# A merged two-block transformer kernel: routing, end and memory attention reordered, and filler products on TensorE while it waits

### What is the reference?

```python
def first_block(...):
    for i in range(DEPTH):
        x = x + (dsa_moba_mixer if i % 2 == 0 else nsa_mixer)(rms_norm(x, norm_mix[i]), ...)
        x = x + memory_cross_attention(rms_norm(x, norm_mem[i]), rms_norm(mem, norm_mem_src[i]), ...)
        x = x + swiglu(rms_norm(x, norm_ffn[i]), ffn_w_in[i], ffn_w_out[i])
...
def hier_moe(h, rg_w, rg_b, re_w, re_b, e_gate, e_up, e_down):
    b_, s_, d_ = h.shape
    xt = h.reshape(b_ * s_, d_)
    g_logits = (xt @ rg_w + rg_b).astype(jnp.float32)
    g_prob = jax.nn.softmax(g_logits, axis=-1)
    p_top, g_idx = lax.top_k(g_prob, 1)
    e_logits = (xt @ re_w + re_b).astype(jnp.float32).reshape(-1, N_GROUPS, EXP_PER_GROUP)
    sel = jnp.take_along_axis(e_logits, g_idx[:, :, None], axis=1)[:, 0]
    v, e_idx = lax.top_k(sel, TOP_K)
    w2 = jax.nn.softmax(v, axis=-1) * p_top
    ids = g_idx * EXP_PER_GROUP + e_idx
    comb = jnp.einsum('tk,tke->te', w2, jax.nn.one_hot(ids, N_EXP, dtype=jnp.float32)).astype(h.dtype)
    y = jnp.zeros_like(xt)
    for e in range(N_EXP):
        he = jax.nn.silu(xt @ e_gate[e]) * (xt @ e_up[e])
        y = y + comb[:, e:e + 1] * (he @ e_down[e])
    return y.reshape(b_, s_, d_)
...
    x = x + hier_moe(rms_norm_2(x, norm2_g[l]), ...)
    return rms_norm_2(x, norm_f_g)
```

### Which lines change?

In the routing, squares for the row scale are taken per half, ahead of the last transposes, and the first step of the inverse root too; one split of VectorE is left out of the wait for counts, and the second and third stand on either side of the first half of the gathered rows. TensorE runs 20, 7 and 4 products into a bank that nobody reads before its waits for the counts, the ranks and the gather. The choice of the overflow experts and their weights moves from VectorE (during expert 4) to GpSimd. The weights of the slots are taken between the two halves of expert 0, and the hidden values of each expert are split ahead of the second half of its down weights. At the end the last down product finishes one half of the output before the other, and scatter, addition, squares, scaling and stores go by halves, with one block of tokens scaled by GpSimd and ScalarE. In memory attention, GpSimd computes the scales of the second pair of query heads, and VectorE scales the first head's probabilities. The inverse root has two instructions less at its start; some splits of weights stand elsewhere.

```diff
+            def mem_q_scales(l):
+                by_token = lambda v: v.rearrange("p (c h) -> p c h", c=C)
+                pool.wait_ge(flag("heads_squared"), HEADS_SQUARED.index(f"memq{l}b") + 1)
+                step(pool.tensor_tensor(by_token(q_sum), by_token(q_sum), half_scale2[:, :].unsqueeze(2).broadcast_to([P, C, 2]), ALU.mult))
+                step(pool.tensor_scalar(q_sum, q_sum, -0.5 / P, -0.5 * EPS, ALU.mult, ALU.add))
+                step(pool.tensor_scalar(q_y.bitcast(I32), q_sum.bitcast(I32), -0.5, SEED, ALU.mult, ALU.add))
+                for _ in range(3):
+                    step(pool.tensor_tensor(q_t, q_y, q_y, ALU.mult))
+                    step(pool.tensor_tensor(q_u, q_t, q_sum, ALU.mult))
+                    step(pool.tensor_scalar(q_u, q_u, 1.5, None, ALU.add))
+                    step(pool.tensor_tensor(q_y, q_y, q_u, ALU.mult))
+                pool.tensor_tensor(mem_q_scale[:, :, 2:4], by_token(q_y), half_scale[:, :].unsqueeze(2).broadcast_to([P, C, 2]),
+                                   ALU.mult).then_inc(flag("mem_q_scaled"), 1)
...
             scale_probs(items0(), L[0]["heads"])
-            scale_probs(items_mem(0), L[0]["mheads"])
+            mem_q_scales(0)
+            scale_probs(items_mem(0), L[0]["mheads"], 1)
...
@@ ScalarE, experts
                         if n == 0:
                             slot_weights(0)
+                            expert_hi(E.up(1))
+                            expert_tanh(0)
...
                     if n:
                         expert_hi(E.down(n - 1))
+                        expert_hidden(n - 1)
                         if n < N_RUN:
-                            expert_hidden(n - 1)
                             expert_tanh(n)
                         if i == 3:
                             picks(g)
                         expert_hi(E.down(n - 1) + 1)
-                expert_hidden(N_RUN - 1)
-                group_out(N_GRP)
+                act.wait_ge(flag("first_half_out"), 1)
+                act.activation(YHI[:, 0:512], y_bank(N_GRP, 0)[:, :], ACT.Copy).then_inc(y_hi, 1)
+                act.wait_ge(unit_used, E.down(N_RUN - 1) + 2)
+                act.activation(YHI[:, 512:D], y_bank(N_GRP, 1)[:, :], ACT.Copy).then_inc(y_hi, 1)
...
@@ ScalarE, the end
-            act.wait_ge(scatter_added, 4 * (N_GRP + 1))
-            squares(x, "final")
+            for n in range(2):
+                for c in range(C):
+                    act.wait_ge(scatter_added, 4 * N_GRP + 2 * n + c + 1)
+                    part = zv(2048, D)[:, c, 512 * n:512 * n + 512]
+                    ins = act.activation(part, x[:, c, 512 * n:512 * n + 512], ACT.Square, accum_out=sumsq[:, 2 * n + c:2 * n + c + 1])
+            ins.then_inc(flag("rows_squared"), 1)
+            act.wait_ge(flag("final_gained"), 2)
+            act.wait_ge(flag("rows_scaled"), ROWS_SCALED.index("final") + 1)
+            for n in range(2):
+                half = XN[:, 0, 512 * n:512 * n + 512]
+                act.activation(half, half, ACT.Copy, scale=row_scale[:, 0:1]).then_inc(flag("out_ready0"), 1)
...
@@ VectorE, inverse root
-                step(dve.tensor_scalar(m, m, 1.0 / d, EPS, ALU.mult, ALU.add))
-                step(dve.tensor_scalar(s_bits[:, first:first + n], m.bitcast(I32), 1, None, ALU.logical_shift_right))
-                step(dve.tensor_scalar(y.bitcast(I32), s_bits[:, first:first + n], -1.0, 1597463007.0, ALU.mult, ALU.add))
-                dve.tensor_scalar(m, m, -0.5, None, ALU.mult)
+                step(dve.tensor_scalar(m, m, -0.5 / d, -0.5 * EPS, ALU.mult, ALU.add))
+                step(dve.tensor_scalar(y.bitcast(I32), m.bitcast(I32), -0.5, SEED, ALU.mult, ALU.add))
...
@@ VectorE, memory attention
+                        if t == 2:
+                            weigh(1)
+                            dve.wait_ge(flag("mem_q_scaled"), l + 1)
...
                     if t == 1:
-                        mem_q_norm(l, 1)
-                    if t == 4:
-                        split_to(first_out)
+                        weigh(0)
+                        for m in range(2):
+                            pm = run.prob[0][:, T * m:T * m + T]
+                            ins = dve.tensor_tensor(pm, pm, item_inv[:, m:m + 1].broadcast_to([P, T]), ALU.mult)
+                        ins.then_inc(prob_scaled, 1)
...
@@ VectorE, routing
             product(N["out"][1:2], None)
+            dve.wait_ge(flag("rows_squared"), ROWS_SQUARED.index("moe") + 1)
+            step(dve.tensor_tensor(sumsq[:, 0:C], sumsq[:, 0:C], sumsq[:, C:2 * C], ALU.add))
+            column_rsqrt(C, (row_scale,), range(1))
             to_t(N["h2turn"], range(2, 4), gain_of(G_N2), ahi, alo)
-            iota = rt[:, 3, :, :]
-            for e in range(N_EXP):
-                ins = dve.memset(iota[:, :, e:e + 1], float(e - N_EXP))
-            step(ins)
-            row_scales("moe")
+            column_rsqrt(C, (row_scale,), range(1, 3))
...
-            expert_lo(E.base)
             dve.wait_ge(flag("moe_prepared"), 2)
             dve.wait_ge(flag("counted"), 1)
...
-            expert_lo(E.base + 1)
+            expert_lo(E.base)
...
             pick_slots(0)
             step(dve.tensor_tensor(totals, totals, TB[0][:, 36:40], ALU.add))
+            expert_lo(E.base + 1)
+            group_rows(0, (0,))
             expert_lo(E.base + 2)
-            group_rows(0)
+            group_rows(0, (1,))
...
@@ TensorE, routing
+            def keep_clock(n):
+                for i in range(n):
+                    pe.matmul(G[2][:, :], ahi[:, i % KC, 0:P], bhi[:, 0:2, :].rearrange("p k t -> p (k t)"), start=True, stop=True)
+
             def rank_tokens():
 
+                keep_clock(20)
                 pe.wait_ge(flag("to_count"), 1)
                 for c in range(C):
                     ins = pe.matmul(TB[0][:, 16:32], ones, HOT12[:, c, :], start=c == 0, stop=c == 1)
                 ins.then_inc(flag("counted"), 1)
+                keep_clock(7)
                 pe.wait_ge(flag("to_count"), 2)
...
             rank_tokens()
+            keep_clock(4)
             group_rows(0)
...
@@ TensorE, experts and end
+                    last = n == N_RUN - 1 and h == 1
+                    for r, m in ((0, 0), (1, 0), (0, 1), (1, 1)) if last else ((0, 0), (0, 1), (1, 0), (1, 1)):
...
+                        if last and (r, m) == (1, 0):
+                            ins.then_inc(flag("first_half_out"), 1)
...
                 if n:
                     expert_turn(n - 1)
+                else:
+                    slot_weights(0)
...
-                else:
-                    slot_weights(0)
...
-            for c in range(C):
-                scatter(N_GRP, c, (y_bank(N_GRP + 1, 0), y_bank(N_GRP + 1, 1)) if c == 0 else TB)
+            pe.wait_ge(picks_out, N_GRP + 1)
+            for n in range(2):
+                pe.wait_ge(y_lo, 2 * N_GRP + n + 1)
+                for c in range(C):
+                    pe.matmul(last_bank(c, n)[:, :], PICK_T[:, P * c:P * c + P], YHI[:, 512 * n:512 * n + 512], start=True, stop=False)
+                    pe.matmul(last_bank(c, n)[:, :], PICK_T[:, P * c:P * c + P], YLO[:, 512 * n:512 * n + 512], start=False, stop=True
+                              ).then_inc(scattered, 1)
```

More of the change, by code:

```diff
@@ L49 @@
 UNIT = 2048
+ROWS_SQUARED = ("mix0", "mem0", "memq0", "ffn0", "mix1", "memq1", "ffn1", "mix2", "moe", "final")
+ROWS_SCALED = ("mix0", "ffn0", "mix1", "ffn1", "mix2", "moe", "final")
+HEADS_SQUARED = ("a", "bq", "bk", "mk0", "memq0", "memq0b", "keys", "q0", "q1", "mk1", "memq1", "memq1b")
+SEED = 1597463007.0 - 2.0 ** 30 - 2.0 ** 22
 EPS = 1e-6
@@ L284, in build @@
         mem_scale = sb("mem_scale", [P, C])
+        q_sum, q_y, q_t, q_u = (sb(n, [P, 2 * C])[:, :] for n in ("q_sum", "q_y", "q_t", "q_u"))
         s_bits = sb("s_bits", [P, 64], I32)
@@ L756, in _, with scale_probs @@
             ins.then_inc(flag("masks_ready"), 1)
-            def scale_probs(items, run):
+            def mem_q_scales(l):
[11 more added lines that the diff above has]
+                                   ALU.mult).then_inc(flag("mem_q_scaled"), 1)
+            def scale_probs(items, run, first=0):
                 for t, it in enumerate(items):
+                    if t < first:
+                        continue
                     p_ = run.prob[(run.first + t) % 4]
@@ L868, in _, with add_up @@
                 for m in range(PER_GRP):
-                    ins = pool.memset(turn_to[:, j, m:m + 1], float((m + 1 + j) % PER_GRP))
-            ins.then_inc(flag("moe_prepared"), 1)
+                    pool.memset(turn_to[:, j, m:m + 1], float((m + 1 + j) % PER_GRP))
+            for g in range(N_GRP):
+                ins = pool.memset(first_of[:, g:g + 1], float(PER_GRP * g))
+            step(ins)
+            pool.memset(over_g, 0.0).then_inc(flag("moe_prepared"), 1)
+            def add_up(out_, parts):
+                step(pool.tensor_tensor(out_, parts[0], parts[1], ALU.add))
```

(111 more changed lines are left out.)

109 lines of the change are left out of this document (53 added, 56 removed).

### Where does the old version spend its time?

The page is one execution under the profiler, slowest core; times in us unless marked ns, Lnnn a source line. Parts: engine busy times, 40 slices in busy tenths (PEclk is TensorE's granted clock), DMA queues, the critical chain, the costliest instruction groups (busy, mean ns, idle before and its releaser), DMA issues.

```text
span 1445.3 us, 18193 instructions
## 1 busy us (share of the span) xinstructions
PE 1324.1 (92%) x6691; PEld 1090.8 (75%) x6691; DVE 1014.2 (70%) x1608; ACT 746.4 (52%) x927; POOL 157.7 (11%) x263
## 2 busy tenths in 40 slices
PE   6999788999999988879999998998769999999994
PEld 5876577888878866767888876786568788888883
DVE  5967576655565765676555558787568898989894
ACT  5654544443435356445434343483427676767672
POOL 0741201000000435020000000410200000000000
PEclk9999899999999979899999999999969999999997
DMA  8451133665565300335665644445549798989870
GB/s 275 170 175 59 59 117 117 204 194 183 191 181 164 110 1 2 111 118 167 197 194 178 202 155 156 145 148 178 230 146 356 284 361 320 364 314 362 317 289 29
DMA packets 122644, 271.83 MB, mean 188 GB/s; under 512 B 15158, under 2 KB 68556, under 8 KB 107980
## 3 DMA queue, kind: packets, MB, share of 16 engines
q1 hardware_dynamic: 122440, 270.84, 55.3%
q10 hardware_dynamic: 132, 0.03, 0.0%
HBM read 269.80 MB, written 1.05 MB: 187 GB/s over the span
## 4 chain that ended last, share of the span: by engine, by line
PE 78%; DVE 14%; ACT 4%; issue 2%; POOL 1%; DMA 0%; SPq 0%; DVEq 0%; ACTq 0%
PE bank L2231 22%; PE bank L2233 22%; PE bank L2232 22%; DVE t_wlo L1354 3%; PE bank L2710 1%; PE bank L2332 1%; ACT t_whi L882 1%; PE bank L2347 1%; PE bank L2305 1%; PE bank L2322 1%; PE bank L2296 1%; DVE t_wlo L1365 1%; DVE t_z L2015 1%; PE bank L2413 1%; PE bank L2770 1%
## 5 line engine op out<-in xcount | busy, mean ns | idle before, releaser
L1354 DVE TENSOR_TENSOR t_wlo<-t_raw,t_whi 128x2048 fp32r<-128x2048 f32 (+3 forms) x144 | 319.8, 2231 | 136.2 <-ACT t_whi L882 135.1
L2231 PE MATMUL bank<-t_whi,t_ahi 128*128 128x512 f32 (+3 forms) x808 | 321.5, 398 | 29.1 <-DVE t_wlo L1354 8.1
L2231 PE MATMUL bank<-t_whi,t_bhi 128*128 128x512 f32 (+1 forms) x800 | 311.9, 390 | 13.6 <-DVE t_shared L1658 5.0
L2232 PE MATMUL bank<-t_wlo,t_ahi 128*128 128x512 f32 (+3 forms) x808 | 316.1, 391 | 0.0
L2233 PE MATMUL bank<-t_whi,t_alo 128*128 128x512 f32 (+3 forms) x808 | 316.1, 391 | 0.0
L882 ACT ACTIVATE t_whi<-t_raw 128x2048 fp32r<-128x2048 f32 (+3 forms) x144 | 263.9, 1843 | 91.5 <-PE bank L2233 87.0
L2233 PE MATMUL bank<-t_whi,t_blo 128*128 128x512 f32 (+1 forms) x800 | 305.9, 382 | 0.0
L2232 PE MATMUL bank<-t_wlo,t_bhi 128*128 128x512 f32 (+1 forms) x800 | 305.4, 382 | 0.0
L2231 PEld LDWEIGHTS bank<-t_whi,t_ahi 128*128 128x128 f32 x808 | 155.1, 192 | 65.0 <-issue 20.3
L2231 PEld LDWEIGHTS bank<-t_whi,t_bhi 128*128 128x128 f32 x800 | 150.9, 189 | 45.0 <-DVE t_shared L1658 5.1
L2233 PEld LDWEIGHTS bank<-t_whi,t_alo 128*128 128x128 f32 x808 | 154.7, 192 | 31.4
(11 more groups left out here) (392 smaller groups left out, 1393.5 us busy)
## 6 DMA issues: line engine op xcount, KB each, us to landing
t_raw<-in_ffn_w_in SPq DMA_DIRECT2D x88, 512.0 KB, 4.7
t_raw<-in_ffn_w_out SPq DMA_DIRECT2D x22, 1024.0 KB, 4.9
t_raw<-in_w_in SPq DMA_DIRECT2D x18, 1024.0 KB, 5.2
t_raw<-in_exp_w_up SPq DMA_DIRECT2D x18, 1024.0 KB, 7.1
t_raw<-in_exp_w_gate SPq DMA_DIRECT2D x15, 1024.0 KB, 7.1
t_raw<-in_exp_w_down SPq DMA_DIRECT2D x15, 1024.0 KB, 6.8
t_memo<-in_exp_w_down SPq DMA_DIRECT2D x14, 1024.0 KB, 6.3
t_feat<-in_exp_w_gate SPq DMA_DIRECT2D x12, 1024.0 KB, 5.1
```

Of the source, the lines that this page charges most:

```text
L1354: dve.tensor_tensor(wlo[slot][:, 0:n], raw[slot][:, 0:n], whi[slot][:, 0:n].bitcast(F32), ALU.subtract).then_inc(lo_done, 1)
L2231: pe.matmul(dst, lhi, rhi_, start=start, stop=False)
L2232: pe.matmul(dst, lhi, rlo_, start=False, stop=False)
```

### How long did it take before?

| | before |
|---|---|
| timed runs | 1439.63 us (1438.88 to 1442.25) |
| profiled execution | 1447.05 us, span 1445.3 us |
| TensorE busy | 1324.1 us (92%) |
| VectorE, ScalarE, GpSimd busy | 1014.2 us (70%), 746.4 us (52%), 157.7 us (11%) |
| granted TensorE clock, whole run | 0.962 |
| chain that ended last | TensorE 78%, VectorE 14%, ScalarE 4% |
| stretch 1045 to 1055 us (routing) | TensorE busy 2.59 us, granted clock 0.57 |
| last expert product issued, span's end | 1428.37 us, 1445.3 us |

### What did the forecast say?

TensorE was taken to bound the kernel, mostly waiting or running slow where the change acts. Routing 12, end 10, memory attentions 4 and roots with moved splits 1 to 2 made 27 us: 1413 us, range 1404 to 1424.

### Did it help?

New time over old: 0.9751, so faster.

The changed kernel took 1405.38 us (median of four, 1402.83 to 1407.19) against 1440.94 us for the kernel before (1438.88 to 1443.56) on the same chip. The ratio is 0.9751, interval 0.9725 to 0.9777: faster by 35.6 us. The profiled execution took 1404.00 us with a span of 1402.3 us. The two profiled executions differ by 43 us, 7 more than the medians, mostly because the one of before was 6 us slower than its own median, at a granted clock of 0.962.

What follows compares the result with a forecast made beforehand.

Steps and rivals of the forecast that it cites:

- 12 in the routing: Routing: earlier squares and scale, splits out of waits, filler products and expert 1's weights split earlier, together 12 us.
- 10 at the end: End: hidden values split ahead of the last weight split, and output work done by halves, together 10 us.
- 4 in the memory attentions: Two memory attentions: most of TensorE's 6.5 us behind GpSimd's scaling goes, less the new GpSimd chain's cost: 4 us.
- 1 to 2 for shorter inverse roots and moved splits: Shorter inverse roots and weight splits moved elsewhere give 1 to 2 us.
- 5.0 us ahead of expert 1: Expert 1's weights split ahead of the slot weights take most of this wait and slow products behind it: 5 us.
- 5.2 us for the last expert's hidden values: End: hidden values ahead of the last split take 4 of these 5.2 us, plus 1.5 of slow clock.
- squares and inverse root ahead of the last transposes: Routing: squares and scale start ahead of the last transposes, saving about 1.5 us.
- the 20 filler products: Routing: they need about 4.6 us at full clock and fit into TensorE's 7.6 us wait for the choices.
- The gather was to fall: Routing: fillers keep full clock, gather falls from 6.67 us to about 3.7 and counting products halve: 4 us.
- where 5 had been expected: End: halved output work puts split, scatter and squares under the products, and ScalarE shares the scaling: 5 us.
- The feared way to a slower kernel: Filler overruns by 4 us, GpSimd's chain adds 3 us per memory attention, experts wait for weights: 1446 us; slower 0.02.

### Why the forecast held in total and missed in its parts

The forecast was 1413 us within 1404 to 1424, as a gain of 27 us: 12 in the routing, 10 at the end, 4 in the memory attentions, and 1 to 2 for shorter inverse roots and moved splits. Measured: 1405.38 us, a gain of 35.6. The direction and the range held, the range by 1.4 us, and partly by luck: the routing gave 4 to 7 of its 12 us, the end somewhat less than its term, and the moved splits, the memory attentions and a place in the experts that no term named gave more.

**The main cause.** TensorE stands still less behind VectorE and GpSimd. In the traces its waits of 5.0 us ahead of expert 1, of 3.3 and 2.9 us behind the two attention loops and of 2.9 us in expert 4 are gone; the 5.2 us for the last expert's hidden values became 1.2, and the waits for GpSimd's scaling in the memory attentions fell from 6.5 to 1.7 us. That is 22.9 us, beside a gain of 35.6 in the time. The rest is the end done by halves, and products that no longer run at the lower clock behind such waits, less a new wait of 3.9 us in the routing; it was not taken apart further. The largest wait of before, 7.6 us for the choices, is not among the gains: it was filled with products that nobody reads, and the counts start 18.7 us after the last half of x instead of 14.0. By the timed runs, routing, experts and end alone took the kernel from 1440.5 to 1420.07 us, 20.4 us, the part ahead of the routing alone from 1440.09 to 1428.91 us, 11.2 us, and both together gave 35.6.

**Moved splits: mis-sized most.** They were put at 1 to 2 us with the shorter roots, without a row, because the sum looked at three stretches only. TensorE's waits of before have one of 3.3 us behind the first attention loop and one of 2.9 behind the second, each for one 2.29 us weight split:

```profile
PE bank L2231 <- DVE t_wlo L1354: 3.3, 1, 3.3
```
```profile
PE bank L2231 <- DVE t_wlo L1354: 2.9, 1, 2.9
```

Putting those splits alone back to their old places cost 7.7 us (1413.1 against 1405.38) and brought both waits back.

**Memory attention: right mechanism, somewhat more.** Forecast 4. TensorE's waits for GpSimd's scaling fell from 6.5 to 1.7 us in all. The chain of 16 small steps that GpSimd took over ran 4.8 us beside the first scores, and TensorE's longest wait in that stretch was 1.4 us. Going from the kernel with old splits to the one with old splits, old memory attention and longer inverse roots of the heads cost 7.0 us (1413.1 to 1420.07) and brought the 6.5 us of waits back; the roots were not taken apart from it, and the intervals of the two ratios to before touch, so the 4 of the forecast is not excluded.

**Routing: forecast 12, in the traces 3.75 and 6.8.** From the last half of x to the transposes of expert 0's hidden values the profile after has 48.00 us where it had been 51.75; three executions of kernels with the same routing (one with the early part put back, one with the attention loops' splits, one with the end) have 44.9 to 45.0. Two steps failed, both ahead of the gather. First, squares and inverse root ahead of the last transposes were to save 1.5 us. Two of VectorE's small steps took 1.29 and 2.57 us instead of 0.17, since they stood still behind GpSimd's multiplication of x by the gain; from the last half of x to the first routing step of VectorE it took 11.5 us where it had taken 8.9. Second, the 20 filler products, whose result nobody reads, were to take 4.6 us and fit into the wait for the choices. TensorE got a wait of 3.9 us by the stalled steps, and its granted clock was 0.50 from 1016 to 1026 us. So the 20 fillers took 7.46 us and outlasted the choices by about 2 us. Instead of some 3.5 us earlier the gather began later: 24.5 us after the last half of x, where it had begun after 21.6. The Trainium skill ("TensorE: Matmul & The Clock Gate", "The HAM clock gate") says that the default state is throttled and that activity releases it. The trace agrees that far: the clock fell in the wait of 3.9 us and rose at about 1026 us, while fillers ran back to back from 1020.4.

The steps behind this came. The gather was to fall from 6.67 us to 3.7. It took 6.78 in this profile, but 3.84 in four others with fillers; in three of these the stall and the slow 20 fillers were the same, and only the clock did not fall again in the 1.4 us wait ahead of the gather. Which of the two an execution gets is chance as far as the record shows. That the fillers are the reason is not shown: leaving all 31 out gave 6.11 us in one trace, and 1406.35 us, the same within the spread. The wait of 5.0 us ahead of expert 1 did go, by taking the slot weights ahead of the second half of expert 0. From the gather's start to the transposes it took 20.6 us in the three executions, where it had taken 30.1.

**Experts: a term that was absent.** The choice of the overflow experts was 20 small steps of VectorE during expert 4, from 1137.1 to 1141 us, and TensorE waited 2.9 us behind it for a weight split:

```profile
PE bank L2231 <- DVE t_wlo L1365: 2.9, 1, 2.9
```

On GpSimd TensorE has no wait for it: experts 1 to 18 took 324.2 us instead of 327.6, and 324.2 to 324.3 in the five other traces that have this part of the change.

**The end: the mechanism came, the size was 7 to 9.** Forecast 10. The wait of 5.2 us became 1.2, and from the last down product's start to the end it took 12.7 us instead of 16.9, a gain of 4.2 where 5 had been expected. From the last transposes to the end the trace has 9.1 us less; the timed runs with the old end put back have 7.0 (1412.33 against 1405.38).

**The feared way to a slower kernel.** It was a filler at the lower clock that overruns by 4 us, a costly GpSimd chain, and experts that wait for their weights. The first came true with 2 us. The others did not: the experts' loads move 331 GB/s instead of 323 and TensorE waits for none of them.

**What stays open.** The part ahead of the routing is worth 11.2 us alone and up to 15 us on top of the rest of the change (1420.07 to 1405.38). The difference of 4 is no more than the intervals allow, and executions of the same instructions differ by as much with the moments at which the clock falls. What the stall of the small steps costs is open as well: putting GpSimd's work later ended the wait of 3.9 us and shortened the stretch to the transposes of expert 0 by 3.7 us in its one trace (41.25 against 44.9 to 45.0), and moved the median by 1.1 us only. What the fillers are worth lies inside the spread too (1405.38 us with them, 1406.35 without).

### What carries over to other kernels?

Read every wait of the bottleneck engine in the whole run, not only in the stretches that the change names: two single waits of about 3 us behind one long weight split each were worth 7.7 us, and they could be read there. Before small VectorE steps are moved earlier, look at what GpSimd does there, for a step of 0.17 us can take 2.6. Size filler products for both levels of the clock: 20 that were to take 4.6 us took 7.3 to 7.5 us in four traces and held up the counts by 2 us, and where they did run at full clock, in 4.8 us, they left a wait of 2.4 us, right behind which the clock fell after all. And look at more than one trace before a gain is put down to the clock.

### What did the runs show of the hardware?

GpSimd and VectorE can block each other for whole instructions. A VectorE operation on 128x2 numbers took 2.57 us beside a GpSimd multiplication of 128x512 and 0.17 us without it; the step of 1.29 us before it ended within 0.01 us of a GpSimd multiplication, and the one of 2.57 us 0.7 us behind the next, with GpSimd's short writes of constants in between. Moved later, GpSimd stopped another VectorE step, which ended within 0.01 us of it. VectorE operations with one operand in PSUM (1.66 us for four of 128x256) ran beside GpSimd as fast as without it. The Trainium skill ("SBUF — State Buffer", "SBUF: two separate sides") says that the port pair shared by the two is an exclusive lock, held for the whole instruction, which a VectorE operation with two SBUF inputs or in a 2-port mode takes; the trace agrees, with 2.48 us for the step that was caught in the second placement.

It works the other way as well. In the kernel after, GpSimd's overflow choice has steps of 0.2 us, and some that took ten times as long beside VectorE's 2.29 us splits of weights in SBUF:

```profile
1050.88 0.21 POOL L920 TENSOR_TENSOR t_z<-t_z 128x12 f32<-128x12 f32 x1
1051.16 2.22 POOL L908 TENSOR_TENSOR t_z<-t_z 128x3 f32<-128x3 f32 x1
...
1054.01 2.24 POOL L922 TENSOR_TENSOR t_z<-t_z 128x4 f32<-128x4 f32 x1
```

Here that costs nothing: no engine has a wait for the choice in this trace.

The second surprise is how much of one profile is clock. With the same instructions ahead of the routing (but for the shorter inverse root of the rows), two executions reached it at 1035.78 and 1027.80 us, at a granted clock of 0.97 and 0.98. In the routing the same instructions, stall included, took 48.00 us once and 44.9 to 45.0 three times. Only experts 1 to 18, with the clock at 1.00, repeat within 0.1 us. A sum by stretches of one trace is therefore good to a few microseconds, and the timed runs of the parts decide.
